# Hybrid decoder layer on 8 cores: stores of cast weights issued by GpSimd, a norm's root moved beside the output projection, no block mask for the first 8 chunks, one bias row per head, block rows loaded in two parts

### Which function is being tuned?

```python
def rms_norm(x, g):
    xf = x.astype(jnp.float32)
    y = xf * lax.rsqrt(jnp.mean(xf * xf, axis=-1, keepdims=True) + EPS)
    return (y * g.astype(jnp.float32)).astype(x.dtype)

def swiglu(x, w_gate, w_up, w_down):
    return (jax.nn.silu(x @ w_gate) * (x @ w_up)) @ w_down

def gmlp_mixer(z, v_norm_g, w_s, b_s):          # causal spatial gating inside 128-position chunks
    u, v = jnp.split(z, 2, axis=-1)
    v = rms_norm(v, v_norm_g)
...
    sv = jnp.einsum('hts,bcshd->bcthd', w, vc) + b_s.T[None, None, :, :, None]
    return u * sv.reshape(bsz, t, A_WIDTH)

def nsa_mixer(...):                             # 8 heads of 64 in 2 groups; Q_BLOCK = 128, SEL_BLOCK = 64, SEL_TOPK = 16
...
    def attend_block(c):
        t0 = c * Q_BLOCK
        tpos = t0 + jnp.arange(Q_BLOCK)
...
        s_c = (jnp.einsum('bghqd,bgnd->bghqn', qb, kc, ...) * SCALE + rb[:, :, t5_bucket(dist_c)])
        p_c = jax.nn.softmax(jnp.where(valid_c, s_c, NEG), axis=-1) * valid_c
        o_c = jnp.einsum('bghqn,bgnd->bghqd', p_c, vc)
        imp = jnp.einsum('bghqn,nj->bgqj', p_c, overlap)
...
        imp = jnp.where(eligible, jnp.where(forced, FORCE, imp), -1.0)
        _, idx = lax.top_k(imp, n_top)          # the 16 best blocks of 64 keys, then attention over them: o_s
...
        # o_w: the same over a sliding window of 512 keys
        o = gb[..., 0:1] * o_c + gb[..., 1:2] * o_s + gb[..., 2:3] * o_w

def reference(x, ...):                          # x (8, 4096, 1024) f32, D_FF = 2816
    h = rms_norm(x, ffn1_norm_g)
    x = x + 0.5 * swiglu(h, ffn1_w_gate, ffn1_w_up, ffn1_w_down)
    h = rms_norm(x, mix_norm_g)
    proj = h @ w_in
    z_a, q, k_c, v_c, k_s, v_s, k_w, v_w, g = jnp.split(proj, SPLIT_OFFSETS, axis=-1)
    y_a = gmlp_mixer(jax.nn.gelu(z_a), gmlp_v_norm_g, gmlp_w_s, gmlp_b_s)
    y_b = nsa_mixer(...)
    x = x + jnp.concatenate([y_a, y_b], axis=-1) @ w_out
    h = rms_norm(x, ffn2_norm_g)
    x = x + 0.5 * swiglu(h, ffn2_w_gate, ffn2_w_up, ffn2_w_down)
    return rms_norm(x, final_norm_g)
```

### Which lines change?

- The stores of cast weights to scratch move from SyncE's queue to GpSimd's. GpSimd issues the store of use i-6 just before it handles use i.
- The root of the norm ahead of the projection (sum over partitions, Ln, Exp) and its eight scaled pieces move from the end of the FFN beside attention to places among the eight groups of the output projection; the sum takes its bank from the ring M there.
- Chunks 0 to 7, where all blocks of keys up to the query are among the 16 chosen, have no block mask: the importance sums, the two searches for the 8 largest, the comparison, the transpose and the copy into QS are left out, and the masked rows of QS stay at the zeros of their memset.
- The table of bias rows in HBM has one row per head (8x512) in place of 128 equal rows for each; one matmul, copy and store take the place of eight, and 6 loads of four heads take the place of 24. The shifted reads run with a step of +1, so the table comes out with its rows reversed, and a reversed identity (`turned`) is the stationary operand that adds it.
- The rows that tell the blocks of keys (`c_erows`) are loaded in two parts: columns 0 to 1023 in FFN 0, the rest at FFN 4.
- The selection constants of blocks 0 and 1 are not loaded.

```diff
--- before.py
+++ after.py
@@ -108,11 +108,12 @@
     st = np.concatenate([one, ov[:, 1:]], axis=1)
     c["c_vcf_static"] = st.reshape(2, 128, 64).transpose(1, 0, 2).copy()
     ew = np.zeros((128, 256), np.float32)
-    ew[np.arange(16), 120 + np.arange(16)] = 1.0
-    ew[32 + np.arange(16), 120 + np.arange(16)] = 1.0
+    ew[np.arange(16), 135 - np.arange(16)] = 1.0
+    ew[32 + np.arange(16), 135 - np.arange(16)] = 1.0
     ew[64, 136:] = 1.0
     c["c_ew"] = ew
     c["c_ident"] = np.eye(128, dtype=np.float32)
+    c["c_turned"] = np.eye(128, dtype=np.float32)[::-1].copy()
     bd = np.zeros((128, 128), np.float32)
     bd[:64, :64] = 1.0
     bd[64:, 64:] = 1.0
@@ -174,7 +175,7 @@
 ).split()
 NW = 10
 DMAS = (
-    ["cg", "csp", "cpl", "cer", "fst", "tabld", "selm", "wtv", "wtr", "ptv", "ptr", "wtvst", "wtrst"]
+    ["cg", "csp", "cpl", "cer0", "cer1", "fst", "tabld", "selm", "wtv", "wtr", "ptv", "ptr", "wtvst", "wtrst"]
     + ["xld%d" % k for k in range(3)]
     + ["xlp%d" % k for k in range(3)]
     + ["xst%d" % k for k in range(3)]
@@ -282,9 +283,6 @@
     G[-1][1].append(("dr", n, 7))
     if post is not None:
         G[-1][1].extend(square(post, 7))
-        G.append((1, root(post)))
-        for k in range(4):
-            G.append((1, [("hn", post, 2 * k), ("hn", post, 2 * k + 1)]))
     return G
 
 
@@ -352,7 +350,7 @@
                 settle(({"c": "p3", "w": "wc", "s": "sw"}[tile.kind],) + units[i - 1])
         G.append((0.4, [("pv", t)]))
         if tile.last:
-            waiting.extend({"c": [("p1",) + u, ("p2",) + u, ("p3",) + u], "w": [("wc",) + u], "s": [("sw",) + u]}[tile.kind])
+            waiting.extend({"c": [("p1",) + u] + [("p2",) + u] * (u[0] >= 8) + [("p3",) + u], "w": [("wc",) + u], "s": [("sw",) + u]}[tile.kind])
 
     def tile(*what):
         t = len(TILES)
@@ -377,6 +375,8 @@
         return [(c, g, "s", kt, i == 0, i == len(sels) - 1) for i, kt in enumerate(sels)]
 
     def mask(u):
+        if u[0] < 8:
+            return
         while any((TILES[t].c, TILES[t].g, TILES[t].kind) == (*u, "c") for t in lag):
             weigh(lag.pop(0))
         settle(("p2",) + u)
@@ -426,9 +426,15 @@
 
     L = []
     n3 = 4 * b + 2
-    if b >= 0:
+    if b < 0:
+        L += root(1) + scaled(1)
+    else:
         for d in range(8):
             L += [("om", b, d), ("oa", b, d)] + square(n3, d)
+            if d == 1 and b < 7:
+                L += root(4 * b + 5)
+            if 2 <= d < 6 and b < 7:
+                L += [("hn", 4 * b + 5, 2 * d - 4), ("hn", 4 * b + 5, 2 * d - 3)]
     if b == 7:
         return L + root(n3) + scaled(n3)
     for i, j in enumerate(QK_COLS):
@@ -451,10 +457,9 @@
     L = norm_steps(0)
     A = ffn_groups(0, mid=4, post=1)
     A[48][1].append(("wst",))
-    for h in range(8):
-        A[40 + 8 * h][1].append(("tab", h))
-    for i in range(24):
-        A[112 + 4 * i][1].append(("tabl", i))
+    A[64][1].append(("tab",))
+    for i in range(6):
+        A[112 + 16 * i][1].append(("tabl", i))
     A[240][1].append(("tabs",))
     L += merged(A, [], 1)
     for b in range(-1, NBLK):
@@ -466,7 +471,7 @@
         if b < 7:
             A = ffn_groups(FFN_IN_Z[b], mid=4 * b + 8) if b in FFN_IN_Z else []
             L += merged(A, proj_groups(b + 1), 0.9)
-    L += merged(ffn_groups(15, pre=27, post=31), [], 1)
+    L += merged(ffn_groups(15, pre=27, post=31), [], 1) + root(31) + scaled(31)
     return L
 
 
@@ -517,7 +522,7 @@
     for nm, shp in shapes.items():
         dr[nm] = nc.dram_tensor(nm, list(shp), F32, kind="ExternalInput").ap()
     outT = nc.dram_tensor("outT", [D, T], F32, kind="ExternalOutput").ap()
-    fsc = nc.dram_tensor("fsc", [8, 128, 512], F32)
+    fsc = nc.dram_tensor("fsc", [8, 512], F32)
     scr = {}
     for nm in ("wg1", "wu1", "wd1", "wg2", "wu2", "wd2", "wfm", "wo", "w1", "wtm_v", "wtm_r"):
         scr[nm] = nc.dram_tensor("scr_" + nm, list(shapes[nm]), BF16).ap()
@@ -558,6 +563,7 @@
     gates = sb("gates", [128, 4, 24], F32)
     selm = sb("selm", [128, 4, 64], F32)
     ident = sb("ident", [128, 128], BF16)
+    turned = sb("turned", [128, 128], BF16)
     bdm = sb("bdm", [128, 128], BF16)
     onesm = sb("onesm", [128, 128], BF16)
     WsT = sb("WsT", [128, 8, 128], BF16)
@@ -595,7 +601,7 @@
     tril = hP[:, 3, 0:256].bitcast(F32)
     wst32 = [hP[:, 4 + 2 * hh:6 + 2 * hh, :].rearrange("p a t -> p (a t)").bitcast(F32).rearrange("p (h t) -> p h t", h=4) for hh in range(2)]
     sqb = PT[0:2]
-    stage = [xb[2][:, i, :] for i in range(6)]
+    stage = [xb[2][:, 1 + i, :] for i in range(6)]
 
     S = {nm: Ev(es.enter_context(nc.semaphore("s_" + nm))) for nm in COMPUTE}
     for nm in DMAS:
@@ -637,7 +643,8 @@
         return S["%s%d" % ("xld" if b < 3 else "xlp", b % 3)].at(b, 7)
 
 
-    TABLES = [(TD, 256, 511, 128), (TS1, 384, 511, 128), ((TCn[0:16], TCn[32:48]), 353, 496, 16)]
+
+    TABLES = [(TD, 129, 1, 128), (TS1, 257, 1, 128), ((TCn[0:16], TCn[32:48]), 113, 16, 16)]
 
     def bias_tables(tile):
 
@@ -647,7 +654,8 @@
         if tile.kind == "c":
             near = 128 - 8 * tile.c + 128 * tile.keys
             return [(EW[:, near:near + 128], TCn[:, g, :, :])] if near >= 0 else []
-        return [(ident[:, :], t) for t in key_tables(tile)]
+        rows = ident if tile.keys == tile.c - 4 else turned
+        return [(rows[:, :], t) for t in key_tables(tile)]
 
     def key_tables(tile):
         g = tile.g
@@ -694,16 +702,14 @@
             tenant[bank] = let_go
             bank_of[use] = bank
 
-        def tab(h):
-            if h == 0:
-                q.wait_ge(*S["csp"].all())
-                q.wait_ge(*S["memset"].at("rbx"))
-            claim(("tab", h), "Z", "tabcp", h)
-            pe.matmul(psb[bank_of["tab", h]][:, :], lhsT=rbx[:, h:h + 1].to_broadcast([33, 128]), rhs=ohs,
-                      start=True, stop=True).then_inc(*S["tabmm"].up(h))
+        def tab():
+            q.wait_ge(*S["csp"].all())
+            q.wait_ge(*S["memset"].at("rbx"))
+            claim("tab", "Z", "tabcp")
+            pe.matmul(psb[bank_of["tab"]][0:8, :], lhsT=rbx, rhs=ohs, start=True, stop=True).then_inc(*S["tabmm"].up())
 
         def ones(ni):
-            claim(("ss", ni), "M" if ni % 4 == 2 else "S" if len(rings["A"]) == 2 else "A", "ln", ni)
+            claim(("ss", ni), "M" if ni % 4 == 2 or (ni % 4 == 1 and ni > 1) else "S" if len(rings["A"]) == 2 else "A", "ln", ni)
             if ni == 0:
                 q.wait_ge(*S["memset"].at("ones"))
             q.wait_ge(*S["add"].at(ni, 7))
@@ -852,8 +858,11 @@
             bank = psb[bank_of["sc", t]]
             rhs = QS[:, g, ci, :, :].rearrange("p h q -> p (h q)")
             if tile.kind == "s":
-                q.wait_ge(*S["cer"].all())
-                q.wait_ge(*S["qm"].at(tile.c, g))
+                q.wait_ge(*S["cer0" if b < 2 else "cer1"].all())
+                q.wait_ge(*S["qk"].at(b, 11))
+                if tile.c >= 8:
+
+                    q.wait_ge(*S["qm"].at(tile.c, g))
                 lhsT = KS[g][:, 128 * tile.keys:128 * tile.keys + 128]
             else:
 
@@ -928,18 +937,17 @@
     def scalar_program(q):
         act = q.e
 
-        def tab(h):
-            q.wait_ge(*S["tabmm"].at(h))
-            act.copy(out=xb[2][:, h, :], in_=psb[bank_of["tab", h]][:, :]).then_inc(*S["tabcp"].up(h))
-            q.wait_ge(*S["tabcp"].at(h))
-            act.dma_start(out=fsc.ap()[h], in_=xb[2][:, h, :]).then_inc(*S["fst"].dma(h))
+        def tab():
+            q.wait_ge(*S["tabmm"].at())
+            act.copy(out=xb[2][0:8, 0, :], in_=psb[bank_of["tab"]][0:8, :]).then_inc(*S["tabcp"].up())
+            q.wait_ge(*S["tabcp"].at())
+            act.dma_start(out=fsc.ap(), in_=xb[2][0:8, 0, :]).then_inc(*S["fst"].dma())
 
         def tabl(i):
             q.wait_ge(*S["fst"].all())
-            st, hh = i // 4, i % 4
-            table, off, step, np_ = TABLES[st % 3]
-            act.dma_start(out=stage[st][0:np_, 128 * hh:128 * hh + 128],
-                          in_=bass.AP(fsc, (st // 3 * 4 + hh) * 65536 + off, [[step, np_], [1, 128]])).then_inc(*S["tabld"].dma(st, hh))
+            table, off, step, np_ = TABLES[i % 3]
+            act.dma_start(out=stage[i][0:np_, :].rearrange("p (h q) -> p h q", h=4),
+                          in_=bass.AP(fsc, i // 3 * 4 * 512 + off, [[step, np_], [512, 4], [1, 128]])).then_inc(*S["tabld"].dma(i))
 
         def sq(ni, k):
             b, which = ni // 4, ni % 4
@@ -951,7 +959,7 @@
                 q.wait_ge(*S["dn"].at(2 * b, k))
                 if b == 0:
                     q.wait_ge(*S["wst"].at(1))
-                    q.wait_ge(*S["tabmm"].at(7))
+                    q.wait_ge(*S["tabmm"].at())
                 else:
                     q.wait_ge(*S["pj"].at(b - 1, PJ_LAST))
                 if b >= 2:
@@ -1273,6 +1281,8 @@
             v.tensor_scalar(out=small[:, 8:12], in0=o3[:, :, 64], scalar1=1e-30, scalar2=None, op0=ALU.max).then_inc(*S["lmax"].up(c, g))
```

(27 more changed lines are left out.)

### Where does the old version spend its time?

The page is one execution under the profiler, slowest core; times in us unless marked ns, Lnnn a source line. Parts: engine busy times, 40 slices in busy tenths (PEclk is TensorE's granted clock), DMA queues, the critical chain, the costliest instruction groups (busy, mean ns, idle before and its releaser), DMA issues.

```text
span 3210.5 us, 59215 instructions; the slowest of 8 cores (3187.8 to 3210.5 us)
## 1 busy us (share of the span) xinstructions
PE 2971.8 (93%) x19322; PEld 1435.4 (45%) x19322; DVE 1417.5 (44%) x3036; ACT 1583.8 (49%) x2829; POOL 232.1 (7%) x440
## 2 busy tenths in 40 slices
PE   6979889999779999999899998999999999899997
PEld 2334334444334444445444554445544455355533
DVE  4345353555225544453535425354254442533153
ACT  2243242445214554366524775257752677578731
POOL 2221213011110100000000100001000000000000
PEclk9999999999889999999999999999999999999999
DMA  9989999547795443534354423634245332422254
GB/s 180 168 163 216 218 166 166 124 146 183 155 211 143 143 133 117 163 106 120 107 167 133 132 83 115 187 95 132 81 139 167 87 100 77 131 65 70 75 148 126
DMA packets 236434, 436.39 MB, mean 136 GB/s; under 512 B 29515, under 2 KB 52043, under 8 KB 234860
## 3 DMA queue, kind: packets, MB, share of 16 engines
q1 hardware_dynamic: 176172, 317.33, 33.4%
q0 software_dynamic: 56256, 112.05, 20.0%
q10 hardware_dynamic: 3712, 3.21, 0.4%
HBM read 454.81 MB, written 62.44 MB: 161 GB/s over the span
## 4 chain that ended last, share of the span: by engine, by line
PE 74%; DMA 10%; DVE 5%; ACT 5%; issue 4%; POOL 0%; SPq 0%; DVEq 0%; ACTq 0%; POOLq 0%
PE psb L743 17%; PE psb L720 16%; PE psb L730 16%; PE psb L869 9%; PE psb L895 5%; PE psb L871 4%; PE psb L757 3%; DMA W<-wu 3%; PE psb L921 2%; DMA W<-wd 2%; DMA W<-scr_w 1%; DMA scr_wu<-W 1%; PE psb L773 1%; DMA W<-wfm 1%; DMA W<-scr_wfm 1%
## 5 line engine op out<-in xcount | busy, mean ns | idle before, releaser
L1073 ACT ACTIVATE PT<-psb 128x512 bf16<-128x512 f32 x1452 | 835.0, 598 | 474.6 <-PE psb L871 238.5
L720 PE MATMUL psb<-hF,W 128*128 128x512 bf16 x2816 | 765.5, 383 | 15.8 <-DVE hF L1160 6.1
L730 PE MATMUL psb<-hF,W 128*128 128x512 bf16 x2816 | 757.1, 382 | 14.2 <-DVE actT L1182 7.8
L743 PE MATMUL psb<-actT,W 128*128 128x512 bf16 x2816 | 716.6, 383 | 11.6 <-DMA W<-wd 11.1
L1166 DVE SCALAR_TENSOR_TENSOR th<-th,psb 128x512 f32<-128x512 f32 x352 | 241.4, 686 | 584.5 <-ACT th L982 584.1
L982 ACT ACTIVATE th<-psb 128x512 f32<-128x512 f32 x352 | 210.2, 597 | 583.0 <-PE psb L720 574.5
L869 PE MATMUL psb<-QS,KS 128*128 128x512 bf16 x1056 | 398.9, 380 | 10.5 <-ACT PT L1073 10.5
L720 PEld LDWEIGHTS psb<-hF,W 128*128 128x128 bf16 x2816 | 257.0, 98 | 281.2 <-issue 47.3
L895 PEld LDWEIGHTS psb<-Vs,PT 128*128 128x128 bf16 x4224 | 265.2, 98 | 258.7 <-issue 30.0
L730 PEld LDWEIGHTS psb<-hF,W 128*128 128x128 bf16 x2816 | 257.5, 98 | 271.2 <-issue 35.2
L743 PEld LDWEIGHTS psb<-actT,W 128*128 128x128 bf16 x2816 | 254.6, 98 | 262.0 <-issue 31.5
(11 more groups left out here) (160 smaller groups left out, 2482.2 us busy)
## 6 DMA issues: line engine op xcount, KB each, us to landing
W<-scr_wg SPq DMA_DIRECT2D x264, 256.0 KB, 2.8
W<-scr_wu SPq DMA_DIRECT2D x264, 256.0 KB, 2.9
W<-scr_wd SPq DMA_DIRECT2D x192, 256.0 KB, 2.7
W<-wg POOLq DMA_DIRECT2D x88, 256.0 KB, 11.6
W<-wu POOLq DMA_DIRECT2D x88, 256.0 KB, 11.6
W<-scr_wd SPq DMA_DIRECT2D x96, 192.0 KB, 2.4
W<-scr_wfm SPq DMA_DIRECT2D x72, 256.0 KB, 4.3
W<-wd POOLq DMA_DIRECT2D x64, 256.0 KB, 12.2
```

Of the source, the lines that this page charges most:

```text
L720: mm = pe.matmul(psb[bank_of["gate", n, f]][:, :], lhsT=wt[:, k, :], rhs=hF[:, k, :], start=k == 0, stop=k == 7)
L730: mm = pe.matmul(psb[bank_of["up", n, f]][:, :], lhsT=wt[:, k, :], rhs=hF[:, k, :], start=k == 0, stop=k == 7)
L743: mm = pe.matmul(psb[bank_of["dn", n, d]][:, :], lhsT=wt[:, f - 8 * s, :], rhs=actT[:, f, :], start=f == 0, stop=f == NF - 1)
L1073: act.activation(out=PT[t % 4][:, :], in_=psb[bank_of["sc", t]][:, :], func=AF.Exp, scale=0.125).then_inc(*S["ex"].up(t))
```

### How fast was the old version?

| | |
|---|---|
| time, median of 3 | 3206.26 us |
| profiled execution | 3212.06 us, span 3210.5 us on the slowest core |
| TensorE busy | 2971.8 us (93%) |
| VectorE, ScalarE, GpSimd busy | 1417.5, 1583.8, 232.1 us |
| mean granted TensorE clock, 8 cores | 0.980 to 0.986 |
| HBM read, written | 454.81, 62.44 MB |

### Faster or slower?

New time over old: 0.9926, so faster.

The changed kernel takes 3182.7 us (median of 3) against 3206.3 us for the kernel before on the same chip; the ratio is 0.9926, 95% interval 0.9903 to 0.9948. Run a second time on another chip it gave 0.9922 (0.9903 to 0.9942). So it is faster by about 24 us, half of the 47 us that were forecast. All medians and ratios in this document leave out executions in which the cores of one die ran at a lower clock than the others.

A forecast was written before the change was run, and what follows sets the result against it. TensorE is busy 93% of the span, so the prediction read the gain only from TensorE's waits. Its terms, 16 + 20 + 4 + 7 = 47 us, gave about 3159 us, range 3132 to 3190 us.

The forecast's parts named there:

- The stores: SyncE's queue: with stores on GpSimd's queue, TensorE waits less for projection and compression weights; 20 of 37 us.
- The root: End of the FFN beside attention: seven waits of about 2.5 us filled by other matmuls; about 16 us.
- The mask: Waits for the comparison, 6.0 us, go away; 4 us count, since DMA engines hold FFN 2 beside the first attention.
- Tables and block rows: Head of the kernel: eight 256 KB stores become a small one, most block rows leave, down weights less late; 7 us.
- The other side: GpSimd's queue: stores hold its loads, 0.5 us on each of 136 FFN weights (68 us), 3227 us; chance of slower 0.09.

### Why was the prediction only half right?

The forecast was 47 us in four terms: 16 for a norm's root moved into the output projection, 20 for taking the stores of cast weights out of SyncE's order, 4 for the missing mask, 7 for smaller tables and later block rows. The direction was right and the size was twice the measured 24 us.

**The stores (20 us forecast, about 3 us measured, 14 us at most by the intervals): this step failed, and it is the largest part of the shortfall.** The mechanism was read rightly from the trace and its price was not. In the kernel before TensorE waited 19.9 us for projection weights and 23.9 us for compression weights from scratch, as SyncE stood before cast weights that had not landed. SyncE's queue in FFN 3 of the kernel before (start us, length us):

```profile
874.39 0.32 SPq L1478 DMA_DIRECT2D scr_wu<-W  x1
883.37 0.32 SPq L1478 DMA_DIRECT2D scr_wg<-W  x1
884.97 0.32 SPq L1478 DMA_DIRECT2D scr_wu<-W  x1
886.62 0.32 SPq L1478 DMA_DIRECT2D scr_wg<-W  x1
888.37 0.32 SPq L1478 DMA_DIRECT2D scr_wu<-W  x1
889.15 0.47 SPq L1486 DMA_DIRECT2D W<-scr_wfm  x1
```

Nothing leaves SyncE for 9 us, and the projection weight goes out behind four more stores. GpSimd's issue takes that away. But FFN 3 is the stretch in which each of 68 weights is read as float32, cast, and written back, and there, over 120 us, the DMA engines are full: 0.97 of the time busy at 211 GB/s before, 1.02 at 214 GB/s after (the share counts packets that overlap). Whether the engines or the memory behind them set this rate no run separates. The bytes are the same, so the waiting moved to the cast weights themselves: 38.7 us of it over the whole span after the change, 13.4 us before. Two kernels show it. With the stores alone put back on SyncE the ratio to the kernel before was 0.9932, against 0.9926 and 0.9922 with them on GpSimd; the stretch with FFN 3 was 4.7 us longer and the one with FFN 1 5.4 us shorter. And with half of the bytes in FFN 3's casts, same queues and order, that stretch fell from 356.6 to 325.7 us, though such a load also lands sooner (6.2 us in place of 11), so that bytes and time of flight are not told apart by it. The prediction had read the engines at seven to nine tenths, from slices of 80 us that average over the edges, and had set off 17 of 37 us for it. The digit 9 stands for 0.9 or more, and that slice (880 to 960 us) is at 1.01; a window laid on the 120 us would have said 0.97, and that nearly all had to be set off. This is as the Trainium skill has it (DMA: Bandwidth & Descriptors, "Issuing engines are not separate DMA queues"): transfers started by different engines "ultimately run on the same 16 DMA engines and interleave with each other". The trace agrees: with the stores on either queue the share is 0.97 or more at 211 to 214 GB/s.

**The root (16 us forecast; about 8 us by the stretches of the kernel before and the changed one, an estimate).** The 2.5 us of waiting at the end of each FFN did go. But 1.5 us came back inside the output projection, as the last addition of the sum stood in VectorE's order behind the addition of a result that TensorE had yet to make, and about 1.2 us behind it, where VectorE, with the scaled pieces and the sums of the next norm both in this phase, came later with the next sum. All waits for norms together are 58.5 us before and 58.5 us after. What is left is about 1.2 us a block (mean over blocks 3 to 6), which makes 8 us for seven blocks if the others gain as much. The last attention lost 3.7 us, where a new wait of 4.3 us stands, so that all that comes after the third output projection and the half projection behind it gained 2.7 us. Moving the one addition ahead of the output projection shortened that phase from 15.9 to 14.2 us and lengthened the next from 27.7 to 28.7 us. The step that failed is the assumption that other matmuls fill the wait: TensorE's order was looked at, and VectorE's, which is in order too, was not. Undoing the move within the changed kernel costs 13 us by the profiled executions and about 16 us by the ratios (0.9976 against 0.9926 and 0.9922), which is the size of the forecast but not the same thing: in two of the seven blocks the first output group then waits 2.3 us for the root to let go of its bank, which it did not in the kernel before. That the missing mask brings this by shifting the ring of banks is read from the code and not shown by a run.

**The mask (4 us forecast, 4.6 us measured).** With the mask alone put back the kernel took 3191.6 against 3187.0 us, and the 6 us of waits for the comparison returned. The wait is clear, the 4.6 us are not clear of the noise.

**Tables and block rows (7 us forecast, 0 to 13 us measured).** The whole of FFN 0 is 10.0 us shorter in the changed kernel (144.1 to 134.1 us). With both put back the kernel took 3188.7 us, 0.9966 of the kernel before, which is 13 us more than the changed kernel; but cores 4 to 7 of the profiled execution end no later, and FFN 0 is only 3.5 us longer on them. This stays open. Part of FFN 0's gain is TensorE's own: eight float32 products for the tables became one (10.2 to 2.1 us).

**The sum.** By the lower sizes 3 + 8 + 4.6 + 0 gives 16 us of the 24 measured; by what each kernel with one part undone lost in its ratio (3, 16, 4 and 13 us) it would be 36 us. With 6 to 9 us either way on each ratio, and parts that act on each other, these runs do not divide the 24 us further. They do say where the gain lies: 10.0 us in FFN 0, 8.2 us beside the first attention, 7.7 us beside the second and 9.0 us in the stretch with FFN 3, less about 9 us that the first three output projections and the half projections behind them lost (in the profiled executions, which differ by 28.7 us). The granted clock may have a share: time at 1.2 GHz fell from 115 to 81 us a core on average. Most of that (33.9 to 12.4 us) lies in the stretch with FFN 3, however, and there the clock buys little: with the stores back on SyncE 32.4 us of it were at 1.2 GHz, and it took 4.7 us more, about what its DMA waits grew by (27.4 to 32.4 us).

**The other side** that was named, GpSimd's order holding up its own loads by 0.5 us a weight, did not come about in that size. The stretch with FFN 1 and FFN 4 is 5.4 us longer with the stores on GpSimd than with them on SyncE, and TensorE waited 7.2 us there for compression weights from scratch against 1.9 us with the stores on SyncE; which transfer held them was not followed up.

### What carries over to other kernels?

A wait that names a transfer says who was last, not what is scarce: before pricing a better order of queues, lay a window on the stretch and read DMA share and GB/s there; at a share near 1 a better order has little left to gain. Price a move by every in-order engine that takes part, and add up all waits of the same kind before and after. When a part is undone to measure it, compare stretch by stretch, since banks and rings that rotate may stand elsewhere and add a wait of their own.

### What did the runs show of the hardware?

- TensorE's low clock costs little where transfers hold the stretch: 12.4 or 32.4 us at 1.2 GHz in the stretch with FFN 3, for 356.6 and 361.3 us, and the 4.7 us between them are about what the waits for DMA differ by (27.4 and 32.4 us).
- Beside output projection 4 it fell at the end of short waits of TensorE. With one of 2.5 us (the kernel before) it fell on 3 of 8 cores, for 3.4 us. With one of 2.5 and one of 2.3 us close together (the root put back) it fell on all 8, at the end of the first for 6.8 us or of the second for 3.4 us; the granted clock was 0.82 over 19 us there and 1.00 on either side. With one of 1.5 us (the changed kernel) it stayed at 1.00 on all 8.
- A load with cast takes far more of the DMA engines than a plain transfer that writes as many bytes (it reads twice as many, float32): the page of the kernel before has GpSimd's queue, mostly such loads, at 112.05 MB for 20.0% of the engines' span and the hardware queue at 317.33 MB for 33.4%, that is 175 against 296 GB/s while busy (MB over share times 3210.5 us).
